# Sum of squares of a context block: folded over sixteen channel chunks on VectorE, then two matmuls

### What does this kernel compute?

```python
def rmsnorm(x, g):                      # over D_MODEL = 2048 channels
    xf = x.astype(jnp.float32)
    y = xf * lax.rsqrt(jnp.mean(xf * xf, axis=-1, keepdims=True) + EPS) * g.astype(jnp.float32)
    return y.astype(x.dtype)

def hybrid_layer(x, ...):
    hn = rmsnorm(x, g_norm1)
    proj = hn @ w_in                    # q, k, v and the three parts of the gated convolution
    q, k, v, gb, gc, hc = jnp.split(proj, ...)
    q = rmsnorm(q, g_q); k = rmsnorm(k, g_k)          # per head of 128
    o_attn = stick_breaking_blocks(q, k_all, v_all, P)
    o_conv = gb * conv3_causal(gc * hc)
    x = x + concat(rmsnorm(o_attn, g_attn_out), rmsnorm(o_conv, g_conv_out)) @ w_out
    h2 = rmsnorm(x, g_norm2)
    return x + (silu(h2 @ w_gate) * (h2 @ w_up)) @ w_down
```

### Which lines change?

For the blocks `a >= 4` VectorE adds the squares over the sixteen channel chunks (`fold`, a `tensor_reduce` from bf16 to float32 over an axis of stride 128), and splits the result into two bf16 parts, `xhi` (rounded) and `xlo` (the remainder). TensorE then sums over partitions by two matmuls, one for each part, instead of sixteen. The square of a block moves one job earlier in the list, the fold stands one job behind it, and the sum stays where it was. Each new operation waits on semaphores for the one before it; `xsq` is released by the fold instead of the sum. The new tiles lie in `big`, in a part that the queries overwrite later.

```diff
+        xfold = big[:, 0:256].bitcast(F32)
+        xhi, xlo = big[:, 256:384], big[:, 384:512]
...
         for a in range(4, NP):
-            put(max(4 * a - 18, -1), "sq", a)
+            put(max(4 * a - 19, -1), "sq", a)
+            put(max(4 * a - 18, -1), "fold", a)
             put(4 * a - 16, "ss", a)
             put(4 * a - 16, "r", a)
             put(4 * a - 15, "h0", a)
             put(4 * a - 14, "h1", a)
 
+        NB = 4
...
             def sums(a):
                 n = cols(a)
-                pe.wait_ge(s_xq, a + 1)
                 if a >= 1:
                     pe.wait_ge(s_lx, a)
+                if a >= NB:
+                    out = pX1[:, (a % 4) * 128:(a % 4) * 128 + n]
+                    pe.wait_ge(s_fp, 2 * (a - NB) + 2)
+                    pe.matmul(out, lhsT=onesb[:, :], rhs=xhi[:, :n], start=True, stop=False)
+                    pe.matmul(out, lhsT=onesb[:, :], rhs=xlo[:, :n], start=False, stop=True).then_inc(s_ss, 1)
+                    return
+                pe.wait_ge(s_xq, a + 1)
                 for k in range(16):
                     ins = pe.matmul(pX1[:, (a % 4) * 128:(a % 4) * 128 + n], lhsT=onesb[:, :], rhs=xsq[:, k, :n], start=k == 0, stop=k == 15)
                 ins.then_inc(s_ss, 1)
...
                 if what == "sq":
                     act.wait_ge(s_x[a % 2], 16 * (a // 2 + 1))
-                    if a >= 1:
+                    if a > NB:
+                        act.wait_ge(s_fd, a - NB)
+                    elif a >= 1:
                         act.wait_ge(s_ss, a)
                     act.activation(out=xsq[:, :, :n], in_=xs[a % 2][:, :, :n], func=AF.Square).then_inc(s_xq, 1)
...
+                if what == "fold":
+                    dve.wait_ge(s_xq, a + 1)
+                    if a > NB:
+                        dve.wait_ge(s_ss, a)
+                    dve.tensor_reduce(out=xfold[:, :n], in_=xsq[:, :, :n].rearrange("p k t -> p t k"), axis=mybir.AxisListType.X,
+                                      op=ALU.add).then_inc(s_fd, 1)
+                    dve.wait_ge(s_fd, a - NB + 1)
+                    dve.tensor_copy(out=xhi[:, :n], in_=xfold[:, :n]).then_inc(s_fp, 1)
+                    dve.wait_ge(s_fp, 2 * (a - NB) + 1)
+                    dve.tensor_tensor(out=xlo[:, :n], in0=xfold[:, :n], in1=xhi[:, :n], op=ALU.subtract).then_inc(s_fp, 1)
+                    return
...
             for what, a in ev[-1]:
-                if what in ("h0", "h1"):
+                if what in ("h0", "h1", "fold"):
                     event(what, a)
...
                 for what, a in ev.get(J, ()):
-                    if what in ("h0", "h1"):
+                    if what in ("fold", "h0", "h1"):
                         event(what, a)
```

More of the change, by code:

```diff
@@ L207, in stage_all @@
         s_wq = [sem(f"wq{i}") for i in range(8)]
-        s_xq = sem("xq"); s_ss = sem("ssx"); s_lx = sem("lx"); s_rx = sem("rx"); s_hh = sem("hh"); s_h = sem("hT"); s_hc = sem("hc")
+        s_xq = sem("xq"); s_fd = sem("fold"); s_fp = sem("foldpart"); s_ss = sem("ssx"); s_lx = sem("lx"); s_rx = sem("rx"); s_hh = sem("hh"); s_h = sem("hT"); s_hc = sem("hc")
         s_K = sem("K"); s_kq = sem("kq"); s_N = sem("N"); s_ln = sem("lnk"); s_rk = sem("rk"); s_kn = sem("kn")
```

### What does the profiler show before the change?

One profiled execution on the slowest core, in us unless ns is written; L12 is line 12 of the kernel. 1 busy time (PEld: TensorE's weight loads), 2 busy tenths in 40 slices (PEclk: granted clock), 3 DMA queues, 4 the chain that ended last, 5 costly groups with the idle time before them and its releaser, 6 DMA issues.

```text
span 2277.6 us, 39095 instructions; the slowest of 8 cores (2262.9 to 2277.6 us)
## 1 busy us (share of the span) xinstructions
PE 2105.6 (92%) x13432; PEld 1237.8 (54%) x13535; DVE 931.1 (41%) x2108; ACT 790.6 (35%) x1425; POOL 270.7 (12%) x373
## 2 busy tenths in 40 slices
PE   2899999989988788888789899999999999999999
PEld 1444444444644444445446466666666666666665
DVE  3344343331267787788756433333333333100000
ACT  2445554443577677777743311010110101000000
POOL 1000000000011222232334200000000000000000
PEclk9999999999999999999889999999999999999999
DMA  7843433426336655454248733334455532255551
GB/s 169 184 124 116 126 109 126 118 86 125 82 66 103 103 101 96 93 99 78 47 109 191 182 72 67 68 74 75 75 100 94 93 72 54 81 129 136 126 121 54
DMA packets 95312, 234.80 MB, mean 103 GB/s; under 512 B 14096, under 2 KB 47376, under 8 KB 88464
## 3 DMA queue, kind: packets, MB, share of 16 engines
q0 software_dynamic: 28224, 119.55, 30.7%
q1 hardware_dynamic: 66896, 112.74, 16.5%
HBM read 308.26 MB, written 43.53 MB: 154 GB/s over the span
## 4 chain that ended last, share of the span: by engine, by line
PE 80%; DMA 8%; DVE 5%; issue 4%; ACT 3%; DVEq 0%; SPq 0%; another core or an unknown queue 0%; ACTq 0%; POOL 0%; POOLq 0%
PE pS L1259 14%; PE bk L1243 14%; PE bk L577 10%; PE pS L572 9%; PE bk L1231 7%; PE pS L1231 7%; PE bk L683 5%; DMA x_keep<-reg 3%; DMA reg<-w_inc 3%; PE pS L585 2%; DMA reg<-x_ctx 2%; PE pS L603 2%; DVE big L1010 1%; PE bk L528 1%; DVE reg L997 1%
## 5 line engine op out<-in xcount | busy, mean ns | idle before, releaser
L1243 PE MATMUL bk<-hown,big 128*128 128x364 bf16 (+1 forms) x2112 | 346.0, 317 | 0.0
L1259 PE MATMUL pS<-reg,mix 128*128 128x364 bf16 (+1 forms) x2112 | 324.6, 317 | 0.0
L1243 PEld LDWEIGHTS bk<-hown,big 128*128 128x128 bf16 x2112 | 206.7, 98 | 117.8
L1259 PEld LDWEIGHTS pS<-reg,mix 128*128 128x128 bf16 x2112 | 206.7, 98 | 117.8
L1284 ACT ACTIVATE big<-big 128x360 f32<-128x360 f32 x132 | 66.6, 505 | 572.2 <-DVE big L1327 567.9
L683 PE MATMUL bk<-hown,reg 128*128 128x390 bf16 (+1 forms) x1152 | 238.0, 322 | 22.0 <-DVE big L970 13.0
L572 PE MATMUL pS<-mix,reg 128*128 128x512 bf16 x999 | 231.8, 381 | 2.5 <-DVE reg L900 0.9
L577 PE MATMUL bk<-reg,mix 128*128 128x512 bf16 x1000 | 224.1, 381 | 1.3
L1231 PE MATMUL bk<-hown,big 128*128 128x364 bf16 (+1 forms) x1056 | 173.0, 317 | 0.0
L1231 PE MATMUL pS<-hown,big 128*128 128x364 bf16 (+1 forms) x1056 | 173.0, 317 | 0.0
L825 ACT ACTIVATE reg<-pS 128x1024 bf16<-128x1024 f32 (+3 forms) x209 | 171.8, 822 | 2.6 <-PE pS L606 1.9
(11 more groups left out here) (144 smaller groups left out, 2323.7 us busy)
## 6 DMA issues: line engine op xcount, KB each, us to landing
reg<-x_ctx SPq DMA_DIRECT2D x32, 1024.0 KB, 5.6
big<-w_gatec POOLq DMA_DIRECT2D x44, 512.0 KB, 5.0
big<-w_upc POOLq DMA_DIRECT2D x44, 512.0 KB, 7.0
mix<-w_downc POOLq DMA_DIRECT2D x16, 1408.0 KB, 13.1
reg<-w_inc POOLq DMA_DIRECT2D x40, 512.0 KB, 9.0
reg<-x_ownT SPq DMA_DIRECT2D x16, 544.0 KB, 5.9
x_keep<-reg SPq DMA_DIRECT2D x16, 544.0 KB, 7.1
hown<-x_keep SPq DMA_DIRECT2D x16, 544.0 KB, 4.9
```

The source lines that it names most:

```text
L1243: ins = pe.matmul(pC[k % 2][:, :n], lhsT=wu[f % 3][:, kc, :], rhs=hb[:, kc, T0:T0 + n], start=kc == 0, stop=kc == 15)
L1259: ins = pe.matmul(pS[ct][:, :n], lhsT=wd[mo % 3][:, f, :], rhs=aT[:, f, T0:T0 + n], start=f == 0, stop=f == NF - 1)
```

### How fast was the old version?

| | |
|---|---|
| time, median of 3 runs | 2274.32 us (2272.23 to 2277.23) |
| span of the profiled execution | 2277.6 us on the slowest core |
| spans of the 8 cores | 2262.9 to 2277.6 us, granted clock 0.983 to 0.988 |
| PE (TensorE) busy | 2105.6 us, 92% |
| DVE (VectorE) busy | 931.1 us, 41% |
| ACT (ScalarE) busy | 790.6 us, 35% |
| POOL (GpSimd) busy | 270.7 us, 12% |

### Did it help?

Change in run time: +3.1%.

The changed kernel is slower: its runs took 2345.6 and 2345.9 us, and the ratio to the kernel before is 1.0307 (95% interval 1.0288 to 1.0327), about +71 us. The forecast was 2292 us, range 2270 to 2318. Two further runs, 2512.9 and 2648.1 us, had one die at a lower granted clock, and such runs are left out of every ratio here.

The account below looks back on a forecast made before the run. The prediction took TensorE to bound the projection stage, busy 99.47 us of 100. Slow sums +27 us, the other 15 sums -17 us and the start about +7 us gave +17 us: 2292 us, range 2270 to 2318.

Parts of the forecast that it names:

- the rival: Main rival in the experiments, not the prediction: VectorE's added work (114 us) slows the stage wherever it stands; no chance given.
- a long wait: Sums ahead of a chunk's fifth key job and behind its eighth: TensorE stalls 3.0 us, 13 sums in steady state.
- the gain of the removed matmuls: Projection stage, 29 blocks: 14 of 16 matmuls removed hold about 0.9 us of TensorE each, 26 us in all.
- That it gets slower, and where: Slower by over 0.2% at 0.78; 13 steady sums meet VectorE behind norm and half a scaling, +27 us.
- The fold's duration: VectorE's added pass over 2048 elements per partition: estimated 2.3 us, from rows of 512 elements and 8x128.
- its slow side: Stalls could halve the granted clock for some us each; no row showed the price; no chance given.
- an earlier square: Some sums start about 0.3 us late behind the square; moving it earlier gives 0.25 us at 15 sums.
- The start: First sums: ScalarE blocks one job sooner, and norm, scaling and fold come behind it; about +7 us.
- the two slow sums: In a chunk, ahead of the fifth key job and behind the eighth: each 3.0 - 0.9 = +2.1 us.
- the two others: Sums that find VectorE ahead, 15 in all: each gives 0.9 + 0.25 us, -17 us together.
- strongest other side: Fold at twice the estimated rate, scaling drifting ahead: stalls vanish, 2250 us; faster by over 0.2% had chance 0.13.

### Why was the prediction wrong: the right place, but its wait and its clock priced too low?

**The main cause.** The kernel got slower by about 71 us because TensorE, which was busy for 99.5 us of 100 in this stage, now waits at 14 of 29 block sums for a fold that VectorE reaches too late: 4.18 us each in the steady part, with the granted clock at half for some 3 to 5 us afterwards. With the fold kept only at the other 15 sums the kernel was 0.24% faster than the one before (ratio 0.9976, interval 0.9959 to 0.9993). With all folds done but not waited for, it was only 0.28% slower. Both together leave the rival, that the added VectorE time costs by itself, no more than about 6 of the 71 us.

**The step that failed.** The forecast priced a long wait at 3.0 us and put nothing in its sum for the clock behind it; measured were 4.18 us and about 2.1 us more. It also took the gain of the removed matmuls too high. The forecast loss was 17 us, so 54 were missing. By the numbers below I estimate that 20 to 25 of these are clock, 17 the longer waits, and about 13 the gain that wasn't there.

**That it gets slower, and where: right.** The forecast held that VectorE's idle half is no proof of room, and that the sums ahead of a chunk's fifth key job and of its first value job find the fold behind a norm and half a scaling. The trace of the changed kernel shows just this queue: norm at 286.8, scaling at 287.5, fold at 289.6, sum at 294.0 us. The other 15 sums go through nearly without a wait (0.30 us).

**The fold's duration: mis-sized, 2.3 us forecast, 3.57 us measured.** I scaled rows of 128 and 512 elements read along stride 1 or from PSUM up to 2048 elements read with a step of 256 bytes. With the squares laid out so that the fold reads them side by side it took 2.28 us, so the estimate was right for another access pattern; the stride is worth 1.3 us. That is the main part of why each wait was 4.2 us and not 3.0, 14 x 1.2 = 17 us in all. The Trainium skill has the rule: "SBUF — State Buffer", section "Door 1: The DMA port swizzle", says that SBUF has lines of 16 bytes and that each access that crosses to a new line pays a penalty. The trace agrees in direction (3.57 against 2.28 us for reading, 1.90 against 8.84 us for ScalarE's writing with a step of 32 bytes).

**The clock: named and left out of the sum.** The forecast put the halved clock on its slow side without a price. It happened behind each of the long waits: the granted clock was 0.50 after 4.18 us of idleness, and eight matmuls took 3.62 us instead of 1.89 (2.9 to 3.4 us behind a chunk's second wait). When 64 throw-away matmuls kept TensorE busy for 3.7 us of the same wait, the clock stayed at 1.00 and 20 to 25 us came back. Where the wait was 2.15 us, the clock stayed at 1.00 too. The rows of before had a price that I didn't take. The same sixteen matmuls took 1.86 us behind the wait of 7.05 us in the start and 1.06 us in the steady part, and TensorE's window there (busy, granted clock, DMA share, GB/s) has 0.57:

```profile
95.00:100.00 5.00, 5.00 (x23) 0.57 0.66 177
```

The Trainium skill, "TensorE: Matmul & The Clock Gate", section "Part 1: The HAM clock gate", describes two clock states by how busy the array has recently been, 1.2 and 2.4 GHz. The trace agrees: 1.00 in steady work, 0.50 behind the long waits.

**The gain of the removed matmuls: too large.** The forecast took 0.9 us for each sum, 14/16 of the 1.06 us that the group of sixteen spans. But the end of that span overlaps the next job. The next job's first matmul came 0.89 us after a sum's first (248.11 to 249.00) before, and 0.12 us (260.59 to 260.71) to 0.24 us (274.98 to 275.22) now: 0.65 to 0.77 us each, some 20 us in 29 sums. The forecast also let an earlier square give back 0.25 us at the 15 sums that don't wait long. There was next to nothing to give back: between 111.7 and 490.7 us of before TensorE was idle for 2.0 us in all. Instead came the 0.30 us wait for the fold: the distance between the two undisturbed sums shrank from 14.82 to 14.39 us, 0.43 us and not 1.15.

**The start: right in size.** Forecast +7 us for the first sums, whose load and square now stand ahead of a fold; the fourth changed sum came at 117.62 instead of 111.73 us, +5.9 us.

**The account of a chunk.** Two waits of 4.18 us, +8.4; the low clock, +4.1 (71.6 against 67.4 us with the waits filled); removed matmuls, two at 0.77 and two at about 0.7, -2.9; two waits of 0.30, +0.6: +10.2 of the +10.8 us measured. In the kernel with the filled waits each of the two sums came some 0.1 us later than here, so the clock is worth a little more than 4.1. The forecast had +4.2 for the two slow sums and -2.3 for the two others. Its strongest other side was a fold at twice the rate it took, some 1.15 us, behind which the waits vanish. No run had such a fold. From the rows of the changed kernel I estimate that it would take 2.4 us off a wait of 4.18 and leave 1.8.

### What carries over to other kernels?

Moving work from the full engine to a half-idle one pays only where the idle engine reaches it in time: read its queue ahead of the consumer, job phase by job phase, not its busy share. Price each wait of the full engine with what its clock does behind it, and fill or shorten waits where they can't be removed. Here the same change at only those sums where VectorE had no norms in its queue turned a loss of 71 us into a gain of 5.

### What did the runs show of the hardware?

- A VectorE reduction of 2048 bf16 elements per partition took 3.57 us with a step of 256 bytes and 2.28 us along stride 1.
- ScalarE's square of 2048 float32 elements to bf16 took 1.90 us with contiguous writes and 8.84 us with writes 32 bytes apart. I had expected a slight rise.
- TensorE's granted clock was 0.50 after an idle wait of 4.18 us, and 1.00 after one of 2.15 us. After waits of 0.88 and 1.93 us with only two short matmuls between them it was 0.50 too, and 24 matmuls of 512 columns took 6.94 us, where they take 5.34 at full clock. So the length of one wait alone doesn't tell it.
